# A transformer stack on one core: wide weight units with their high products sorted ahead of their low ones, and one late column group at two norm boundaries

### What is the reference?

```python
def first_block(x, ...):                      # x: [1, 256, 2048], float32
    h = x
    for i in range(2):
        hn = rms_norm(h, mix_norm[i])
        h = h + (mixer_a if i == 0 else mixer_b)(hn, ...)
        h = h + conv_ffn(rms_norm(h, ffn_norm[i]), ...)   # 2048 -> 2 x 5632 -> 2048
    return rms_norm(h, final_norm)

def hybrid_layer(x, pre_g, post_g, w_in, b_in, w_out, ...):
    h = rms_norm_2(x, pre_g)
    p = split_columns(h @ w_in + b_in)
    ...                                       # four attention kinds, gated, into mix
    return x + rms_norm_2(mix @ w_out, post_g)

def reference(...):
    x = first_block(...)
    for l in range(2):
        x = hybrid_layer(x, ...)
    return x
```

### What was edited?

In every wide unit the 16 high products of 512 columns come first, and they wait only for the high part of the weights; the 16 low products of 256 columns follow. The bank sums are the same. At the two boundaries behind the FFNs one column group instead of two is late: the last FFN part runs through column group 2 before group 3, and group 2 is added, transposed and made into h inside it. At the final boundary x is transposed before it is multiplied by the final gain; the product of the final gain and the first pre-norm gain is applied when h is made. Mixer B's first two slabs take their first K half each before their second halves. The weights are loaded in the new order.

```diff
+def down_order(part, last):
+
+    order = [(2 * pair + cg, k) for pair in range(2) for k in range(0, part, 4) for cg in range(2)]
+    return order[0:part // 2] + sorted(order[part // 2:]) if last else order
+
+
+def b_unit(s):
+
+    return (s % 2, s // 2) if s < 4 else (s // 2, s % 2)
...
-            for pair in range(2):
-                for k in range(0, part, 4):
-                    for cg in range(2):
-                        units.append(rows(w["w_down"][layer], done + k, 4, (2 * pair + cg) * 512, 512))
+            for cg, k in down_order(part, done + part == FFC):
+                units.append(rows(w["w_down"][layer], done + k, 4, cg * 512, 512))
...
+def wide_high(c, pe, u, banks, k0):
+
+    pe.wait_ge(c.w_high, u + 1)
+    wh = split_view(c, u)[0]
+    for i in range(2):
+        for k in range(8):
+            pe.matmul(banks[:, i, :], wh[:, k, i * P:(i + 1) * P], c.h[:, k0 + k, :, :].rearrange("p a n -> p (a n)"),
+                      start=k0 + k == 0, stop=False, skip_group_check=True)
+
+
+def wide_low(c, pe, u, banks, k0):
+
+    pe.wait_ge(c.w_low, u + 1)
+    wl = split_view(c, u)[1]
+    for i in range(2):
+        for k in range(8):
+            ins = pe.matmul(banks[:, i, 0:S], wl[:, k, i * P:(i + 1) * P], c.hh[:, k0 + k, :],
+                            start=False, stop=k0 + k == KT - 1, skip_group_check=True)
+    return ins
...
-        act.wait_ge(c.x_taken, self.taken0 + 2 * (g + 1))
+        act.wait_ge(c.h_low, 4 * self.n + g + 1)
...
+        dve.wait_ge(c.x_turned, 4 * self.n + g + 1)
...
-        elif self.kind == "final":
-            pe.wait_ge(c.x_scaled, 2 * (g + 1))
...
-            for g in self.late:
-                self.turn(pe, g)
+            self.turn(pe, 3)
...
-        if s == 0 and self.kind == "final":
-            for g in self.late:
-                self.square_early(act, g)
+        final = self.kind == "final"
+        if s == 0 and final:
+            self.square(act, 2)
         if s == 1:
-            for g in self.late:
-                self.high(act, g)
-            for g in self.late:
-                self.square(act, g)
+            self.high(act, 3)
+            if final:
+                self.square_early(act, 3)
+            else:
+                self.square(act, 3)
         if s == 2:
+            if final:
+                self.square(act, 3)
             self.root(act)
         if s == 3:
...
+            self.take(dve, 3)
+        if s == 1:
+            self.low(dve, 3)
+        if s == 2:
             if self.kind == "final":
-                for g in self.late:
-                    self.scale(dve, g)
-        if s == 1:
-            for g in self.late:
-                self.low(dve, g)
-        if s == 2:
+                self.scale(dve, 3)
...
+            first = c.gain[:, GAIN_PRE:GAIN_PRE + KT]
+            dve.tensor_tensor(first, first, c.gain[:, GAIN_END:GAIN_END + KT], ALU.mult)
...
+            def leave_scalar(act, j):
+
+                final = leave.kind == "final"
+                if j in (1, 2, 4):
+                    leave.high(act, j - 1 - j // 4)
+                if final and j in (2, 3, 5):
+                    leave.square_early(act, j - 2 - j // 5)
+                if final and j in (4, 5):
+                    leave.square(act, j - 4)
+                if not final and j in (3, 4, 5):
+                    leave.square(act, j - 3)
...
+            def leave_vector(dve, j):
+
+                if j in (-1, 0, 3):
+                    leave.take(dve, min(j + 1, 2))
+                if j in (1, 2, 4):
+                    leave.low(dve, j - 1 - j // 4)
+                if leave.kind == "final" and j >= 3:
+                    if j == 3:
+                        dve.wait_ge(fg_loaded, 16)
+                    leave.scale(dve, j - 3)
...
+                    bank = up_banks(n0).start + q % 2 * 2
+                    wide_high(c, pe, u, c.psum[:, bank:bank + 2, :], q // 2 * 8)
+                    wide_low(c, pe, u, c.psum[:, bank:bank + 2, :], q // 2 * 8).then_inc(c.w_used, 1)
+
+            def down(u0, s0, slabs, g0):
+                for j, (g, k0) in enumerate(down_order(2 * slabs, g0 == 8)):
+                    if j % slabs == 0:
+                        pe.wait_ge(added, s0 + slabs - 1 + j // slabs)
+                    if g0 == 8 and j - slabs in (1, 2, 4):
+                        leave.turn(pe, j - slabs - 1 - (j - slabs) // 4)
+                    u = u0 + 4 * slabs + j
                     pe.wait_ge(c.w_low, u + 1)
+                    if g == 0:
+                        pe.wait_ge(lowered, s0 + k0 // 2 + 2)
                     wh, wl = split_view(c, u)
-                    for m in range(2):
-                        bank = c.psum[:, up_banks(n0).start + q % 2 * 2 + m, :]
-                        for k in range(8):
-                            kt = (q // 2) * 8 + k
-                            pe.matmul(bank[:, :], wh[:, k, m * P:(m + 1) * P], c.h[:, kt, :, :].rearrange("p a n -> p (a n)"),
-                                      start=kt == 0, stop=False, skip_group_check=True)
-                            ins = pe.matmul(bank[:, 0:S], wl[:, k, m * P:(m + 1) * P], c.hh[:, kt, :],
-                                            start=False, stop=kt == 15, skip_group_check=True)
+                    for t in range(TB):
+                        for k in range(4):
+                            ins = three(pe, down_bank(g, t)[:, :], c.yh[:, k0 + k, t * P:(t + 1) * P],
+                                        c.yl[:, k0 + k, t * P:(t + 1) * P], wh[:, k, :], wl[:, k, :],
+                                        k0 + k == 0, k0 + k == 2 * slabs - 1)
...
-        return s // 2 - 1 if s % 2 == 0 and 2 <= s <= B_STEPS else None
+        if s in (3, 4):
+            return s - 3
+        return s // 2 - 1 if s % 2 == 0 and 4 < s <= B_STEPS else None
...
-        m, q = s // 2, s % 2
+        m, q = b_unit(s)
...
+        if kind < 2:
+            wide_high(c, pe, u, c.psum[:, first:first + 2, :], 8 * q)
+            wide_low(c, pe, u, c.psum[:, first:first + 2, :], 8 * q).then_inc(c.w_used, 1)
+            return
...
-        to_b = Boundary(c, GAIN_MIX + KT, [2, 3])
+        to_b = Boundary(c, GAIN_MIX + KT, [3])
...
-        to_first = Boundary(c, GAIN_PRE, [2, 3], "final")
+        to_first = Boundary(c, GAIN_PRE, [3], "final")
```

More of the change, by code:

```diff
@@ L44 @@
 H2 = 4
+B_SLABS = 9 * (B_HEADS // 2)
+B_STEPS = 2 * B_SLABS
+B_SLOTS = 12
 N_CMP = (S - 32) // 16 + 1
@@ L47 @@
 FFN_PARTS = (16, 16, 12)
-GAIN_MIX, GAIN_FFN, GAIN_PRE = 0, 2 * KT, 4 * KT
+GAIN_MIX, GAIN_FFN, GAIN_PRE, GAIN_END = 0, 2 * KT, 4 * KT, 6 * KT
 class Item:
@@ L118, in weight_units @@
     ffn(0)
[L119 to L123, removed]
+    for s in range(B_STEPS):
+        m, q = b_unit(s)
+        units.append(rows(w["b_w_qkv"][0], 8 * q, 8, (m % 9 * B_HEADS + m // 9 * 2) * P, 256))
     for half in range(2):
@@ L174, in make_core @@
     c.bcol = sb("bias_columns", [P, 2, CHUNKS])
-    c.gain = sb("gain", [P, 6 * KT])
+    c.gain = sb("gain", [P, 7 * KT])
     c.eps = sb("eps", [P, 1])
@@ L390, in squares_early @@
     def squares_early(self, g):
-        return 2 * (g + 1) if g not in self.late else 4 * self.late[0] + 2 * (g - self.late[0] + 1)
+        return (2, 4, 8, 14)[g]
     def turn(self, pe, g):
@@ L439, in square @@
         c = self.c
-        act.wait_ge(c.h_low, 4 * self.n + g + 1)
+        if self.kind == "final":
+            act.wait_ge(c.x_scaled, 2 * (g + 1))
+        else:
+            act.wait_ge(c.h_low, 4 * self.n + g + 1)
         for t in range(TB):
@@ L565, in enter_act @@
             self.take_row(act)
-            if self.kind == "final":
+            if final:
                 c = self.c
@@ L588, in enter_dve @@
         if s == 0:
-            for g in self.late:
-                if g != self.late[0] or len(self.late) == 1 or self.kind == "final":
-                    self.take(dve, g)
+            self.take(dve, 3)
+        if s == 1:
+            self.low(dve, 3)
+        if s == 2:
             if self.kind == "final":
-                for g in self.late:
-                    self.scale(dve, g)
-        if s == 1:
-            for g in self.late:
-                self.low(dve, g)
-        if s == 2:
+                self.scale(dve, 3)
             self.stats(dve)
@@ L755, in qkv_product @@
     with st:
-        gain_rows = sb("gain_rows", [6 * KT, P])
+        gain_rows = sb("gain_rows", [7 * KT, P])
         g_loaded, g_turned, g_taken = (sem(x) for x in ("gains_loaded", "gains_turned", "gains_taken"))
@@ L788, in _ @@
                              c.w[name].rearrange("l (k p) -> (l k) p", p=P)).then_inc(g_loaded, 16)
+            sp.dma_start(gain_rows[GAIN_END:GAIN_END + KT, :],
+                         c.w["final_norm"].rearrange("(k p) -> k p", p=P)).then_inc(g_loaded, 16)
             load_group(0)
@@ L848, in _ @@
             dve.wait_ge(g_turned, 1)
-            dve.tensor_copy(c.gain[:, :], c.bank[2][:, 0:6 * KT]).then_inc(g_taken, 1)
```

(76 more changed lines are left out.)

### What did one profiled run look like?

The page is one execution under the profiler, slowest core; times in us unless marked ns, Lnnn a source line. Parts: engine busy times, 40 slices in busy tenths (PEclk is TensorE's granted clock), DMA queues, the critical chain, the costliest instruction groups (busy, mean ns, idle before and its releaser), DMA issues. The chain is left out here.

```text
span 3383.8 us, 43195 instructions
## 1 busy us (share of the span) xinstructions
PE 3314.3 (98%) x18176; PEld 2853.1 (84%) x18176; DVE 2019.5 (60%) x2447; ACT 1625.1 (48%) x1875; POOL 0.2 (0%) x4
## 2 busy tenths in 40 slices
PE   8999999999999999999999999999899999999998
PEld 7768888888888999988888888887798888898886
DVE  6765674774665555555666576565555654664654
ACT  5555553553444434443554454354454653464753
POOL 0000000000000000000000000000000000000000
PEclk9999999999999999999999999999999999999999
DMA  6525556556565555555555555554654456754444
GB/s 229 171 88 181 185 195 209 187 190 214 186 205 181 176 186 178 183 181 179 182 187 187 197 185 191 193 187 163 220 178 140 143 172 224 228 168 137 157 158 174
DMA packets 499049, 615.53 MB, mean 182 GB/s; under 512 B 21733, under 2 KB 383343, under 8 KB 497832
## 3 DMA queue, kind: packets, MB, share of 16 engines
q1 hardware_dynamic: 495400, 606.48, 54.3%
q10 hardware_dynamic: 3456, 6.29, 0.5%
HBM read 606.39 MB, written 12.63 MB: 183 GB/s over the span
## 5 line engine op out<-in xcount | busy, mean ns | idle before, releaser
L232 DVE TENSOR_TENSOR low<-raw,high 128x2048 fp32r<-128x2048 f32 (+3 forms) x564 | 1242.5, 2204 | 912.8 <-ACT high L224 912.5
L224 ACT ACTIVATE high<-raw 128x2048 fp32r<-128x2048 f32 (+3 forms) x564 | 1041.1, 1847 | 1305.1 <-PE bank L251 610.5
L1193 PE MATMUL bank<-h,high 128*128 128x512 f32 x2816 | 995.3, 399 | 2.0 <-PEq L1626 1.0
L1195 PE MATMUL bank<-h,low 128*128 128x256 f32 x2816 | 790.7, 281 | 0.0
L1193 PEld LDWEIGHTS bank<-h,high 128*128 128x128 f32 x2816 | 529.1, 188 | 134.2 <-issue 2.8
L1195 PEld LDWEIGHTS bank<-h,low 128*128 128x128 f32 x2816 | 531.9, 189 | 0.2
L249 PE MATMUL bank<-high,y_high 128*128 128x512 f32 x1208 | 473.7, 392 | 4.0 <-DVE hy_tmp L2661 2.3
L251 PE MATMUL bank<-high,y_low 128*128 128x512 f32 x1208 | 471.6, 390 | 0.0
L250 PE MATMUL bank<-low,y_high 128*128 128x512 f32 x1208 | 471.5, 390 | 0.0
L2286 PE MATMUL bank<-h,high 128*128 128x512 f32 x1088 | 391.9, 404 | 0.0
L249 PE MATMUL bank<-high,h 128*128 128x256 f32 (+4 forms) x1112 | 362.2, 326 | 2.3 <-DVE h L432 1.3
(11 more groups left out here) (270 smaller groups left out, 2874.5 us busy)
## 6 DMA issues: line engine op xcount, KB each, us to landing
raw<-in_w_up SPq DMA_DIRECT2D x176, 1024.0 KB, 5.0
raw<-in_w_down SPq DMA_DIRECT2D x88, 1024.0 KB, 5.1
raw<-in_w_in SPq DMA_DIRECT2D x84, 1024.0 KB, 5.0
raw<-in_b_w_qkv SPq DMA_DIRECT2D x72, 1024.0 KB, 4.9
raw<-in_w_out SPq DMA_DIRECT2D x32, 1024.0 KB, 5.0
raw<-in_a_w_qkv SPq DMA_DIRECT2D x24, 1024.0 KB, 5.0
raw<-in_b_w_o SPq DMA_DIRECT2D x24, 1024.0 KB, 5.0
raw<-in_a_w_o SPq DMA_DIRECT2D x16, 1024.0 KB, 5.1
```

The costliest lines, as they stand in the source:

```text
L224: act.activation(c.high[u % SPLIT][:, 0:n], c.raw[u % RAW][:, 0:n], ACT.Copy).then_inc(c.w_high, 1)
L232: dve.tensor_tensor(c.low[u % RAW][:, 0:n], c.raw[u % RAW][:, 0:n], c.high[u % SPLIT][:, 0:n].bitcast(F32), ALU.subtract).then_inc(c.w_low, 1)
L1193: pe.matmul(bank[:, :], wh[:, k, m * P:(m + 1) * P], c.h[:, kt, :, :].rearrange("p a n -> p (a n)"), start=kt == 0, stop=False, skip_group ...
L1195: ins = pe.matmul(bank[:, 0:S], wl[:, k, m * P:(m + 1) * P], c.hh[:, kt, :], start=False, stop=kt == 15, skip_group_check=True)
```

### How fast was the old version?

| what | value |
|---|---|
| time, median of 3 | 3380.45 us (3377.6 to 3381.12) |
| the profiled execution | 3385.7 us, its span 3383.8 us, mean granted clock 0.993 |
| PE busy | 3314.3 us (98% of the span) |
| DVE busy, ACT busy | 2019.5 us (60%), 1625.1 us (48%) |
| wide matmuls, FFN (L1193 high, L1195 low) | 2816 of each, mean 399 and 281 ns |
| wide matmuls, hybrid (L2286, L2288) | 1088 of each, mean 404 and 280 ns |
| wide matmuls, mixer B (L1759, L1761) | 768 of each, mean 400 and 282 ns |
| weight load of a low product (PEld, L1195) | mean 189 ns |
| HBM read | 606.39 MB, 183 GB/s over the span |

### What was predicted before the run?

TensorE, busy 3314.3 of 3383.8 us, was taken as the bound; 3380 - 28 (stream) - 11 (idle stretches) = 3341 us, taken as 3344 because a unit still switches width twice, range 3318 to 3371.

### Faster or slower?

The edit saved 0.94% of the run time.

The changed kernel takes 3348.4 us (median of 4 runs, 3348.08 to 3350.5) against 3380.73 us: 0.9906 of the time before, 95% interval 0.9891 to 0.9922, which is 32 us less. The profiled execution took 3350.5 us, its span is 3348.7 us, 35.1 us shorter than the span before. The profiled execution of the kernel before (3385.7 us) was 5 us slower than that kernel's median, so differences between the two traces can be a few us larger than those between medians.

A forecast was written before the change was run, and what follows sets the result against it.

The forecast's parts named there:

- The stream: Wide units: equal-width runs take 0.3465 us a pair, 6 ns less than alternating; over 4672 pairs, 28 us go.
- the two changes of width that each unit still has: Wide units: each still switches width twice, so 3344 us was taken instead of 3341.
- The rival that streaming h is slow: Wide units: if streaming h costs the 6 ns, only the waits are won, near 3369 us; no chance of its own.
- The rival that a run of low products can't hide its weight loads: Wide units: 189 ns loads unhidden cost 10 ns more each, 47 us in all, 3391 us; chance of slower 0.05.
- Starting before the low part is ready: Wide units: waiting for the high part alone adds little, as almost no unit waits for its low part.
- The idle stretches: Entering the hybrid block (10.8 us of waiting) and B (3.3 us): 11 of these 14 us come back.
- B has two more half units of work before the late columns: Entering mixer B: this extra work helps win back the 3.3 us wait for h's last columns; no separate size.
- the transposes no longer wait for the final gain: Entering the hybrid block: helps win back the 10.8 us wait for the final gain's product; no separate size.

### Why was the prediction right, and what it had wrong?

**The main cause.** The gain of 32 us comes mostly from the order of matmuls inside the wide weight units. With the alternation of 512-column high and 256-column low products put back, and the boundaries as changed, the kernel took 3371.8 us; sorted, it takes 3348.4 us. That is 23.4 us for 4672 pairs, 5.0 ns a pair, and it lies on the path because TensorE is busy for 98% of the span. Sorting by width also makes the operands change less often, but a change of operands costs nothing that shows: in the down projections they change from matmul to matmul at one width, and the step is 0.227 us all the same (timeline of the kernel before):

```profile
1035.95 0.39 PE L249 MATMUL bank<-high,y_high 128*128 128x512 f32 x1
1036.18 0.39 PE L250 MATMUL bank<-low,y_high 128*128 128x512 f32 x1
1036.41 0.39 PE L251 MATMUL bank<-high,y_low 128*128 128x512 f32 x1
```

Why a change of width costs time, no run shows.

**The stream: right in its mechanism, too large in its size.** The prediction took the step of 512-column products from a down projection (0.2267 us) and that of 256-column ones from a value projection (0.1198 us), found their sum 6 ns under an alternating pair, and asked for 28 us, of which it kept back 3 for the two changes of width that each unit still has. The settled steps are as it said: in the trace after, the high products of a unit come down to 0.2267 us and the low ones to 0.120 us. What it missed is the way there. Mean steps from start to start over the 208 wide units that follow another one directly, worked out from the start times in the trace:

```
high product  1       2       3       4       5       6 to 16
us            0.2333  0.2358  0.2283  0.2325  0.2308  0.2267
low product   1       2       3 to 15  16
us            0.1133  0.1192  0.1200   0.1208
```

After a run of low products the first five high ones together lose 0.2333 + 0.2358 + 0.2283 + 0.2325 + 0.2308 - 5 x 0.2267 = 0.027 us, and the first two low ones win back 0.0075 us. So a unit takes 5.567 us, not 16 x 0.3465 = 5.544 us, and over 292 units that is 292 x 0.023 = 6.7 us, where the forecast had kept back 3. An alternating stream never settles: with the alternation put back, the high step had a mean of 0.2357 us and the low one 0.1168 us. With runs of four highs and four lows the kernel took 3360.4 us and four pairs 1.40 us, which the first four high steps and the low steps of the table had forecast (1.4032 us, 3361 us); a fixed price for each change from low to high, four a unit instead of sixteen, would have given 3353 us.

**The rival that streaming h is slow falls.** The prediction allowed that the 0.2267 us of the down projection hold only where weights are streamed. In the changed kernel h streams over the wide weights, and the step settles at 0.2267 us all the same.

**The rival that a run of low products can't hide its weight loads falls too.** It would have cost 10 ns a product. Low products in a run step by 0.120 us, as in the value projection, while their weight loads last 191 ns on the average (groups of PEld, the kernel after):

```profile
L280 PEld LDWEIGHTS bank<-h,low 128*128 128x128 f32 x4672 | 599.0, 191 | 22.7
```

**Starting before the low part is ready.** The prediction gave this little, and it is nothing that the runs can tell apart: with each unit made to wait for its low part the kernel took 3349.6 us against 3348.4.

**The idle stretches: near in the sum, with new waits inside.** Forecast were 11 us of the 14 that TensorE waited at two boundaries; with the alternation put back the boundaries alone won 8.8 us (3380.6 to 3371.8). By the traces the waits at the two boundaries shrank by 3.3 us at B and by 10.8 - 4.4 - 1.5 = 4.9 us at the final one, 8.2 us together; another 2.9 us came from the wait in the first hybrid layer that the prediction did not name. That B has two more half units of work before the late columns was a miscount: it has one unit more. At mixer B all of the 3.3 us wait went, and more, since in the trace it had carried a fall of the clock; in how many of the runs without a trace it did, is not known. The windows view of PE, of the kernel before and then of the changed one, from about the end of B's first unit:

```profile
1046.00:1060.00 14.00, 10.68 (x53) 0.76 0.24 78
```

```profile
1041.00:1055.00 14.00, 14.00 (x87) 1.00 0.60 193
```

Before, TensorE did 16 transposes from 1046.85, then waited 3.32 us, and the pairs from 1052.88 on ran at the lower of the two clocks, 1.2 GHz (windows view, granted clock 0.50, then timeline of the kernel before):

```profile
1053.00:1057.00 4.00, 4.00 (x14) 0.50 0.00 0
```

```profile
1052.07 0.80 PE L1759 MATMUL bank<-h,high 128*128 128x512 f32 x1 [3.32 <-DVE h L432]
...
1052.88 0.63 PE L1759 MATMUL bank<-h,high 128*128 128x512 f32 x1
...
1056.72 0.63 PE L1759 MATMUL bank<-h,high 128*128 128x512 f32 x1
```

Six pairs took 3.84 us there (0.64 us each, against 0.35 at full clock). The prediction had no term for this. Taking B's first two slabs one after the other again cost 3.6 us (3352.0 us) with a wait of 2.6 us and no fall of the clock. So the interleaving removed what was left of the wait, and the fall had gone with another part of the change; that it was the second late column group, with 8 of the 16 transposes, is likely, but no run puts that group back alone.

At the final boundary the step "the transposes no longer wait for the final gain" held, but a new wait took back much of it. The timeline of the changed kernel, ACT, DVE and PE:

```profile
2333.62 0.60 ACT L412 ACTIVATE bank<-x 128x512 f32<-128x512 f32 x1 [3.93 <-DVE h L462]
...
2334.87 1.90 ACT L234 ACTIVATE high<-raw 128x2048 fp32r<-128x2048 f32 x1
...
2336.80 2.29 DVE L242 TENSOR_TENSOR low<-raw,high 128x2048 fp32r<-128x2048 f32 x1 [3.21 <-ACT high L234]
2339.01 1.28 DVE L384 TENSOR_TENSOR x<-bank,x 128x512 f32<-128x512 f32 x2
...
2340.34 1.97 PE L438 MATMUL bank<-ident,x 128*128 128x128 f32 x8 [4.36 <-DVE x L384]
```

ScalarE's early squares (L412) now wait for h's low part, and the split of the next weight unit stands behind them in ScalarE's order; VectorE's part of that split stands ahead of the sum of group 2, and TensorE, which had finished that group, waits 4.4 us for the sum. Together with the 1.5 us by which the wait for the token factors grew (0.7 to 2.2), 5.9 of the 10.8 us came back as other waits. That a chain in ScalarE's and VectorE's program order makes this wait is read from the trace; no run took it apart.

Behind both of these waits TensorE runs at 1.2 GHz for a while in the changed kernel too, as it did at this boundary before (windows view of PE, granted clock 0.50; first the kernel before, then the changed one):

```profile
2353.00:2358.00 5.00, 5.00 (x16) 0.50 0.06 23
```

```profile
2340.50:2345.00 4.50, 4.50 (x15) 0.50 0.00 0
2376.50:2379.00 2.50, 2.50 (x7) 0.50 0.00 0
```

From the final boundary into the first hybrid layer TensorE worked 15.5 us at the lower clock before and 11.4 us after, by the clock records of the two traces; at half speed that is some 2 us won, an estimate, for which the prediction had no term either.

**The total.** 28 + 11 us less 3 kept back, and 3344 us, were forecast; 23.4 + 8.8 us came, and 3348.4 us. The term that was mis-sized in the stream is the cost of the two changes of width, 3 us where the steps show 6.7. That the idle stretches came near is partly luck: at the final boundary 5.9 us of the forecast gain came back as other waits, while a wait in the first hybrid layer and the clock gave time that had not been counted.

### What carries over to other kernels?

On a kernel that TensorE fills, count the distance from start to start, not durations, and compare it between streams of one width and streams of mixed width: here sorting matmuls by width won 23 us of 3372 without taking away any work. Price short runs by their own first steps, not by the settled ones: runs of four kept only half of the gain (3360.4 us, between 3371.8 alternating and 3348.4 sorted). When the last part of a boundary moves into an earlier stage, look at what stands ahead of it in the other engines' program order, or the wait comes back under another name.

### What did the runs show of the hardware?

After a run of 256-column matmuls, each of the first five 512-column ones takes 2 to 9 ns longer to the start of the next than the settled 226.7 ns, and the first 256-column one after a run of 512-column ones takes 7 ns less than the settled 120.0 ns. The pattern was the same in the 208 units that directly follow another. The settled steps differ by 226.7 - 120.0 = 106.7 ns for 256 columns, which is one column a cycle at 2.4 GHz; at that rate 512 columns take 213.3 ns, and about 13 ns stand above the columns at either width.

The Trainium skill (TensorE: Matmul & The Clock Gate, "Back-to-back issue gap") gives 2.5 ns above the columns for a matmul by itself, and says that in a stream with weight loads "the per-MM spacing is set by *both* ops". The 13 ns found here, where every matmul has a weight load of its own, do not contradict the second, but no run here shows that the weight loads make them; the same section's 131 ns for 512 columns in such a stream does not hold for this kernel's 32-bit operands, whose settled step is 226.7 ns.

The clock fell at mixer B of the kernel before around 16 transposes and 3.3 us of idle time, and stayed at full speed (1.00) with 8 transposes and 2.6 us of idle time there, with the first two slabs taken one after the other. It fell in the changed kernel after only 2.2 us of idle time, at the token factors of the final boundary:

```profile
2375.43 0.71 PE L535 MATMUL bank<-ident,token_stat 128*128 128x128 f32 x4 [2.19 <-ACT token_stat L520]
...
2376.70 0.63 PE L261 MATMUL bank<-high,h 128*128 128x512 f32 x1
```

So the length of the wait alone does not tell in these traces whether the clock falls.
